# RWKV cumulative decays as two rounded products with an exact triangle, and gate's token shift moved ahead

### What does this kernel compute?

```python
def _rwkv7_time_mix(h, mu, w_r, w_k, w_v, w0, w1, w2, a0, a1, a2, g1, g2,
                    k_k, k_a, r_k, ln_w, ln_b, w_o, v_first, v_mix):
    xx = _token_shift(h) - h
    xr, xw, xk, xv, xa, xg = [h + xx * mu[i] for i in range(6)]
    r = (xr @ w_r).astype(f32)
    k = (xk @ w_k).astype(f32)
    v = (xv @ w_v).astype(f32)
    w = -jax.nn.softplus(-(w0 + jnp.tanh(xw @ w1) @ w2).astype(f32)) - 0.5
    a = jax.nn.sigmoid((a0 + (xa @ a1) @ a2).astype(f32))
    g = jax.nn.sigmoid(xg @ g1) @ g2
    ...
    decay = jnp.exp(-jnp.exp(w))
    ...
    _, ys = lax.scan(_rwkv7_step, state0, xs)
    ...
```

### What does the change do?

The triangles hold zeros and whole ones, and the constant moves into the scale of the exponentials. The sigmoid of each tile is split into a rounded high piece (a copy on ScalarE) and a low piece (a subtraction on VectorE), and each sum is made of two rounded passes with the rounded triangle, which ScalarE copies once. The pieces lie where two rows of parameters and the gate's input lay, so those two rows (`rw_ln_w_2`, `rw_ln_b_2`) are loaded later. The query's low input piece moves to the room of `v_`, so that gate's token shift no longer waits for the query product and stands ahead of the value weights' splits.

```diff
 CONST = {}
+DECAY = -float(np.exp(-0.5))
...
-    c = -np.exp(-0.5)
-    parts["rwcum"] = c * (incl - half_to_mid)
-    parts["rwcumx"] = c * (strict - half_to_mid)
+    c = DECAY
+    parts["rwcum"] = incl - half_to_mid
+    parts["rwcumx"] = strict - half_to_mid
...
+        s_high = [view_r(23552, D), rounded("const", CONST["pool"][0] + D, D)]
+        s_low = [view_r(23552 + D, D), view_r(16384 + D, D)]
+        sums_r = view_r(25600, 2, P)
...
-        x_low = {"w_rk": view_r(6144, KD, S), "w_rr": view_r(4096, KD, S), "w_rv": view_r(6144, KD, S)}
+        x_low = {"w_rk": view_r(6144, KD, S), "w_rr": view_r(12288, KD, S), "w_rv": view_r(6144, KD, S)}
...
             def cumulative(t):
+                pe.wait_ge(sem("sums_r"), 1)
+                pe.wait_ge(sem("s_low"), t + 1)
                 for c in range(2):
-                    for which in ("rwcum", "rwcumx"):
+                    w = slice(c * 512, (c + 1) * 512)
+                    for i, which in enumerate(("rwcum", "rwcumx")):
                         ps = fill(pe, "A", f"{which}.{c}.{t}")
-                        nc.tensor.matmul(ps[:, :], C(which), s_[:, t, c * 512:(c + 1) * 512],
-                                         start=True, stop=True).then_inc(full["A"], 1)
+                        nc.tensor.matmul(ps[:, :], sums_r[:, i], s_high[t][:, w], start=True, stop=False)
+                        nc.tensor.matmul(ps[:, :], sums_r[:, i], s_low[t][:, w],
+                                         start=False, stop=True).then_inc(full["A"], 1)
...
                 if name == "lw":
                     high_act(act, "w_rr", 0, 0)
+                    act.wait_ge(sem("const2_in"), 16)
+                    at = CONST["rwcum"][0]
+                    nc.scalar.copy(sums_r.rearrange("p a b -> p (a b)"), const[:, at:at + 2 * P]).then_inc(sem("sums_r"), 1)
...
             x_high_act("w_rv", xi[0], 8)
+            await_moved(act, "lw.1.1")
+            nc.scalar.copy(s_high[0], s_[:, 0]).then_inc(sem("s_high"), 1)
...
-                    nc.scalar.activation(Ep[:, w], ps[:, :], ACT.Exp)
-                    nc.scalar.activation(Em[:, w], ps[:, :], ACT.Exp, scale=-1.0).then_inc(moved["A"], 1)
+                    nc.scalar.activation(Ep[:, w], ps[:, :], ACT.Exp, scale=DECAY)
+                    nc.scalar.activation(Em[:, w], ps[:, :], ACT.Exp, scale=-DECAY).then_inc(moved["A"], 1)
                     ps = take(act, "A", f"rwcumx.{c}.{t}")
-                    nc.scalar.activation(Ex[:, w], ps[:, :], ACT.Exp).then_inc(moved["A"], 1)
+                    nc.scalar.activation(Ex[:, w], ps[:, :], ACT.Exp, scale=DECAY).then_inc(moved["A"], 1)
                 if t == 0:
                     high_act(act, "w_rv", 1, 0)
                     high_act(act, "w_rv", 1, 4)
+                    nc.scalar.copy(s_high[1], s_[:, 1]).then_inc(sem("s_high"), 1)
...
-            for i, name in enumerate(("rw_k_k_2", "rw_k_a_2", "rw_r_k_2", "rw_ln_w_2", "rw_ln_b_2")):
+            for i, name in enumerate(("rw_k_k_2", "rw_k_a_2", "rw_r_k_2")):
...
+        def norm_rows(sp):
+            peek(sp, "rwcumx.1.0")
+            for i, name in enumerate(("rw_ln_w_2", "rw_ln_b_2"), 3):
+                sp.dma_start(rows5[:, i], A[name].to_broadcast([P, D])).then_inc(sem("norm_rows_in"), 16)
...
-                if i >= 2:
-                    peek(dve, ("w_rk.1.1", "lwlow", "lalow", "w_rr.1.1")[i - 2])
+                if 2 <= i < 5:
+                    peek(dve, ("w_rk.1.1", "lwlow", "lalow")[i - 2])
...
+            def s_low_dve(t):
+                dve.wait_ge(sem("s_high"), t + 1)
+                V.tensor_tensor(s_low[t], s_[:, t], s_high[t].bitcast(F32), ALU.subtract).then_inc(sem("s_low"), 1)
...
             x_low_dve("w_rv", xi[0], 5)
+            shift(5)
+            s_low_dve(0)
             low_dve(dve, "w_rv", 0, 0)
             low_dve(dve, "w_rv", 0, 4)
             copy_chunk_dve(dve, "w_rr.1.1", r_[:, 1, 512:1024])
-            shift(5)
             low_dve(dve, "w_rv", 1, 0)
             low_dve(dve, "w_rv", 1, 4)
             ps = take(dve, "D", "fraw")
             V.tensor_copy(fraw.rearrange("p q t c -> p (q t c)"), ps[:, 0:64]).then_inc(moved["D"], 1)
+            s_low_dve(1)
...
-            dve.wait_ge(sem("rows5_in"), 80)
+            dve.wait_ge(sem("rows3_in"), 48)
...
+            pool.wait_ge(sem("norm_rows_in"), 32)
...
-                stream(sp, names[rows:])
+                gate = unit_at["g1"]
+                stream(sp, names[rows:gate])
+                norm_rows(sp)
+                stream(sp, names[gate:])
```

More of the change, by code:

```diff
@@ L2767, in rwkv_rows @@
         def rwkv_rows(sp):
-            for i, name in enumerate(("rw_k_k_2", "rw_k_a_2", "rw_r_k_2", "rw_ln_w_2", "rw_ln_b_2")):
+            for i, name in enumerate(("rw_k_k_2", "rw_k_a_2", "rw_r_k_2")):
                 src = A[name] if name != "rw_r_k_2" else A[name].rearrange("a h d -> a (h d)")
-                sp.dma_start(rows5[:, i], src.to_broadcast([P, D])).then_inc(sem("rows5_in"), 16)
+                sp.dma_start(rows5[:, i], src.to_broadcast([P, D])).then_inc(sem("rows3_in"), 16)
+        def norm_rows(sp):
+            peek(sp, "rwcumx.1.0")
+            for i, name in enumerate(("rw_ln_w_2", "rw_ln_b_2"), 3):
+                sp.dma_start(rows5[:, i], A[name].to_broadcast([P, D])).then_inc(sem("norm_rows_in"), 16)
         def rwkv_dve(dve):
```

### What does the profiler show before the change?

The page is one execution under the profiler, slowest core; times in us unless marked ns, Lnnn a source line. Parts: engine busy times, 40 slices in busy tenths (PEclk is TensorE's granted clock), DMA queues, the critical chain, the costliest instruction groups (busy, mean ns, idle before and its releaser), DMA issues.

```text
span 1257.5 us, 19968 instructions
## 1 busy us (share of the span) xinstructions
PE 1144.0 (91%) x8495; PEld 850.0 (68%) x8495; DVE 735.5 (58%) x1189; ACT 281.1 (22%) x475; POOL 92.2 (7%) x86
## 2 busy tenths in 40 slices
PE   6999999899775669999999999999998899999997
PEld 5865657676343333997588888677777775788886
DVE  5647553542211112675587877677866457888774
ACT  5412332430000002434100000326345321000000
POOL 2001000010000000120000000000110541000000
PEclk9999999999988889999999999999999999999999
DMA  9653126179999999532965551335300328655500
GB/s 345 225 201 134 67 84 252 65 271 401 420 421 419 421 422 400 208 136 68 317 204 178 175 183 67 101 108 177 113 3 4 137 62 279 226 176 173 192 1 33
DMA packets 106639, 247.33 MB, mean 197 GB/s; under 512 B 7169, under 2 KB 61456, under 8 KB 94130
## 3 DMA queue, kind: packets, MB, share of 16 engines
q1 hardware_dynamic: 106356, 245.84, 53.5%
q0 software_dynamic: 144, 0.15, 0.1%
q10 hardware_dynamic: 46, 0.01, 0.0%
HBM read 244.93 MB, written 1.05 MB: 196 GB/s over the span
## 4 chain that ended last, share of the span: by engine, by line
PE 82%; DMA 8%; DVE 5%; SPq 2%; issue 2%; ACT 2%; POOL 0%; DVEq 0%
PE bank L486 16%; PE bank L488 15%; PE bank L487 15%; DMA arena<-expert_w_gate 8%; PE bank L351 7%; PE bank L337 4%; PE bank L1399 4%; PE bank L1414 2%; PE bank L2526 2%; SPq L307 1%; PE bank L2507 1%; PE bank L1450 1%; PE bank L2398 1%; PE bank L1841 1%; PE bank L449 1%
## 5 line engine op out<-in xcount | busy, mean ns | idle before, releaser
L486 PE MATMUL bank<-work_rounded,work_rounded 128*128 128x512 f32 (+2 forms) x768 | 301.6, 393 | 10.8 <-DVE work_rounded L1775 5.2
L488 PE MATMUL bank<-work_rounded,work_rounded 128*128 128x512 f32 (+2 forms) x768 | 296.0, 385 | 0.0
L487 PE MATMUL bank<-ring_w_rounded,work_rounded 128*128 128x512 f32 (+2 forms) x640 | 247.0, 386 | 0.0
L486 PEld LDWEIGHTS bank<-work_rounded,work_rounded 128*128 128x128 f32 x768 | 144.2, 188 | 39.7 <-issue 8.2
L488 PEld LDWEIGHTS bank<-work_rounded,work_rounded 128*128 128x128 f32 x768 | 144.2, 188 | 27.1
L487 PEld LDWEIGHTS bank<-ring_w_rounded,work_rounded 128*128 128x128 f32 x640 | 121.1, 189 | 21.1 <-issue 0.5
L1293 ACT ACTIVATE arena<-bank 128x256 f32<-128x256 f32 x52 | 20.0, 384 | 414.7 <-PE bank L488 336.5
L1399 PE MATMUL bank<-arena 128*32 128x256 f32 x896 | 70.7, 439 | 45.6 <-DMA arena<-expert_w_gate 39.3
L1775 DVE TENSOR_TENSOR ring_w_rounded<-arena,work_rounded 128x1024 fp32r<-128x1024 f32 x84 | 102.9, 1225 | 2.9
L1774 DVE CAST work_rounded<-arena 128x1024 fp32r<-128x1024 f32 (+1 forms) x140 | 93.8, 670 | 0.3
L1399 PEld LDWEIGHTS bank<-arena 128*32 128x32 f32 x896 | 37.6, 126 | 74.5 <-issue 63.0
(11 more groups left out here) (423 smaller groups left out, 1621.5 us busy)
## 6 DMA issues: line engine op xcount, KB each, us to landing
arena<-expert_w_up SPq DMA_DIRECT2D x29, 1024.0 KB, 22.2
arena<-expert_w_down SPq DMA_DIRECT2D x28, 1024.0 KB, 26.3
arena<-expert_w_gate SPq DMA_DIRECT2D x27, 1024.0 KB, 17.0
arena<-ffn_w_gate SPq DMA_DIRECT2D x22, 1024.0 KB, 5.4
arena<-ffn_w_up SPq DMA_DIRECT2D x22, 1024.0 KB, 8.0
arena<-ffn_w_down SPq DMA_DIRECT2D x22, 1024.0 KB, 5.3
arena<-hy_w_in SPq DMA_DIRECT2D x12, 856.0 KB, 12.6
arena<-w_in SPq DMA_DIRECT2D x8, 1024.0 KB, 13.6
```

Source lines behind the costliest of these rows:

```text
L486: nc.tensor.matmul(out, lhsT[0], rhs[0], start=first, stop=False)
L487: nc.tensor.matmul(out, lhsT[0], rhs[1], start=False, stop=False)
L488: return nc.tensor.matmul(out, lhsT[1], rhs[0], start=False, stop=last)
```

### How long did it take before?

| what | before |
| --- | --- |
| time, median of 3 runs | 1259.33 us (1258.81 to 1264.24) |
| profiled execution: its time, its span | 1259.32 us, 1257.5 us |
| PE (TensorE matmul) busy | 1144.0 us, 91% of the span |
| PEld (TensorE weight load) busy | 850.0 us, 68% |
| DVE (VectorE) busy | 735.5 us, 58% |
| ACT (ScalarE) busy | 281.1 us, 22% |
| chain that ended last, by engine | PE 82%, DMA 8%, DVE 5%, ACT 2% |
| L2420, the cumulative sums | 16 records of 592 ns each, first at 881.0 us, last at 914.4 us |

### What was expected?

TensorE was taken to set the pace where the change acts; two cumulative stages at 1.6 us less each gave 1259.3 - 3.2 = 1256.1 us, all else adding nothing. Predicted 1256.0 us, 8 times in 10 between 1253.5 and 1258.8 us.

### What happened to the run time?

New time over old: 0.9976, so close to no change.

The changed kernel took 1258.18 us (median of 20 runs) where the kernel before took 1261.48 us beside it; the ratio is 0.9976 with a 95% interval of 0.9966 to 0.9986, about 3.0 us less (0.0024 x 1261; the medians differ by 3.30 us). The forecast was 3.2 us less than 1259.3 us. Single runs of either kernel spread over some 8 us (1256.45 to 1264.42 us before), more than the effect, and the two profiled executions happen to have the same span of 1257.5 us; so the traces are compared stage by stage.

A forecast was written before the change was run, and what follows sets the result against it.

The forecast's parts named there:

- The price of a rounded pass: TensorE's cumulative stages: eight rounded passes at 0.23 us replace eight fp32 records at 0.43 us, 1.6 us less a stage.
- The added copies and subtractions: ScalarE and VectorE: two copies, two subtractions of 128x1024 and a small triangle copy; none of their time reaches TensorE's path.
- the slower outcome of about 1264 us: Second stage's low piece or the moved shift holds TensorE back some 8 us; slower by over 0.5% had chance 0.03.
- The later value weights: Exponentials stop waiting 2.74 us for gate's shift, so the value weights' later half is split about 3 us earlier.
- the shift's new place gives no time of its own: Gate's shift ahead of the value weights' splits: TensorE needed no word from VectorE or ScalarE there, so no gain.
- VectorE and ScalarE to hang behind TensorE: Where the change acts, TensorE's products run without a gap from query to value product; the other two engines follow.

### Why was the prediction right, and where it was thin?

The main cause is the shorter products. Each of the two stages of cumulative sums cost TensorE 3.43 us as plain fp32 products and 1.8 us as eight rounded passes at 0.23 us, and TensorE went from product to product without a gap there. The stage from the first sum to the inverse fell from 57.56 to 54.34 us, 3.22 us, and the time by a ratio of 0.9976 (0.9966 to 0.9986), about 3.0 us. With the sums as plain products again and every other part of the change left in, the kernel took 1262.25 us, 1.001 times the kernel before (0.9991 to 1.0029).

- The price of a rounded pass was read from passes of the same shape beside the sums, and held: 8 x 0.23 us, 1.6 us less in each stage. The Trainium skill, in "FP8 and Floating Point Precision", section "TensorE Precision Notes", says that a true fp32 product takes four passes through the array; the trace agrees nearly, as a plain product here is two records of 0.43 us, 0.86 us, 3.8 times a rounded pass. The time itself was forecast as 1256.0 us and came out at 1258.18 us; that difference is the base, as the three runs of the kernel before that were known had a median of 1259.33 us and the twenty beside the change 1261.48 us.
- The added copies and subtractions stayed off TensorE's path, as foreseen. ScalarE's first copy fell into its wait for the value weights, and the first low piece of the value weights began 3.57 us before the first sum, where it began 3.65 us before it (884.75 - 881.18, 881.00 - 877.35). The second tile's low piece was ready 15 us before its product. So the slower outcome of about 1264 us, in which a low piece or the shift would have held TensorE back, did not come; its 8 us were read from no row.
- The later value weights were said to be split about 3 us earlier. Measured from the first sum, the first of the two splits began at 5.23 instead of 8.00 us, 2.8 us earlier; the second waited 0.99 us for its weights to land. VectorE's row work then began only 1.1 us earlier (898.54 - 884.75 = 13.79 us, for 895.90 - 881.00 = 14.90 us), since that wait and one more subtraction of 1.21 us stand ahead of it. This term was mis-sized, but nothing hung on it in the sum.
- That the shift's new place gives no time of its own holds as far as it was shown: with plain sums it brought none. The step was thin in one way: it took VectorE and ScalarE to hang behind TensorE with room to spare and did not ask how much. TensorE gained 3.22 us in the stage and VectorE's row work only 1.1 us, so the room shrank: at ScalarE's copy of the gate's second tile, which waits for the last row operation, from 2.55 us (925.56 - 923.01) to 0.36 us. That copy is not where the room ends, though. It waited 0.74 us for VectorE in the kernel with only the high piece's passes and 0.84 us in the one with four more row products, and in neither did TensorE lose time by it. The place where late row work was seen to reach TensorE is the second tile's exponentials, ahead of which the changed kernel has 2.27 us of room. With four more row products, 5.0 us, they waited 2.64 us, the stage grew by 4.14 us and the time was back at 1.0006 of the kernel before. So the shift's place may well protect the gain, which is not shown: with the shift put back and the rounded passes kept the kernel took 1260.21 us, 0.9991 of the kernel before (0.9979 to 1.0003). That leans to a loss, as the full change's 0.9976 lies just outside, but the two intervals overlap and the stage in its trace was lengthened by the clock, by 1.6 us. What the shift's place is worth beside the shorter products stays open.

### What carries over to other kernels?

Where one engine runs without a gap, price the operation by its step from one record to the next in that very stretch, and multiply; here 3.2 us were reckoned and 3.22 us measured from the first sum to the inverse. Then look at the engines just behind it: a gain on the leading engine that they don't share eats their room, and the next microsecond taken from the same place may bring nothing, as the second stage of sums showed: with the low piece's passes left out, half of all, it still took 1.8 us, because TensorE then waited for the exponentials that free its banks. When single runs spread over 8 us and the effect is 3, compare stages of the trace and the granted clock in them before comparing spans.

### What did the runs show of the hardware?

The granted clock fell to half in the same place of the program in all traces, during or just behind the 32 products of four columns at the chunks' ends that follow tile 0's sums, but not for equally long. The mean over 880 to 900 us was 0.91 in four of the traces and 0.83 in the two with plain sums in the changed kernel and with the shift put back, a difference of 1.6 us in a stage where only 3.2 us were at stake. Why the stretch was longer in these two is not shown, with one trace of each. In the run with four more row products a wait of 2.69 us on TensorE was followed by products at half rate (a granted clock of 0.55 over 918 to 921 us) that cost another 1.43 us, half as much again as the wait itself. The Trainium skill, in "TensorE: Matmul & The Clock Gate", section "Part 1: The HAM clock gate", says that the gate passes either half or all of the clock's pulses, which agrees with the two steps of one and the same pass in the value product, by the chain of the kernel after:

```profile
890.54 0.23 PE bank L488
...
891.53 0.43 PE bank L488
```

The step is 0.23 us where the clock is full and 0.43 us where it is at half: the granted clock was 1.00 from 896 to 898 us, where the chain steps by 0.23 us, and 0.50 from 892 to 894 us, where it steps by 0.43 us.
